# Three reorderings in a one-core decoder step: a residual addition at a stage boundary, the first scores of attention, and the cache blocks' maximum and exponential

### Which function is being tuned?

```
a   = rmsnorm(h) ; z = a @ w_in                      # one input projection
o_r = retention(q_r, k_r, v_r)                       # 4 heads, chunks of 128 tokens
o_l = softmax((q_lat.c_kv + q_pe.k_pe) * scale) @ c_kv   # latent attention, 4 heads, causal / over the cache
h   = h + concat(norm(o_r) * silu(g_r), o_l @ w_uv) @ w_out
u   = rmsnorm(h) @ w_up ; c = causal_conv3(u) ; h = h + (silu(c_g) * c_a) @ w_down
y   = rmsnorm(h)
```

### What was edited?

It has three parts; nothing is computed anew and no instruction is added but a branch of no consequence.

1. In attention, PE issues the long scores of item 0 ahead of the meta scores, and the meta scores of a head no longer wait until those of the head before are complete.
2. In the items up to 31, DVE makes the next item's row maximum ahead of the block's maximum, and ACT makes the third piece's copy and the next item's exponential ahead of the block's exponential. (From item 32 on ACT had that order already and DVE keeps the old one.)
3. At the seam, DVE does the last residual addition (tile 8) and the first low part of the feed-forward weights between the second and the third instruction of tile 6's token sums; the second low part comes after tile 6's `norm.lo` and ahead of the normalisation of tile 8. `token_sums` is cut in two functions for that.

```
@@ scalar, attention
                         for part in range(2):
                             empty(act, place["keys", k, part], copy)
-                        if block_at(k, 0) is not None:
-                            block_exp(block_at(k, 0))
                         empty(act, place["keys", k, 2], copy)
...
                     if k + 1 < NI:
                         exp_part(k + 1)
-                    if k >= PAGES and block_at(k, 0) is not None:
+                    if block_at(k, 0) is not None:
                         block_exp(block_at(k, 0))
                     if k < PAGES:
                         turned(k)
@@ vector, attention
-                    if block_at(k, 0) is not None:
+                    if k >= PAGES and block_at(k, 0) is not None:
                         block_max(block_at(k, 0))
                     if block_at(k, 2) is not None:
                         take_part(block_at(k, 2))
                     if k + 1 < NI:
                         max_part(k + 1)
+                    if k < PAGES and block_at(k, 0) is not None:
+                        block_max(block_at(k, 0))
@@ tensor, attention
                         out = block_b[:, 0, h * META:(h + 1) * META]
-                        if h:
-                            pe.wait_ge(S["meta"], h)
                         score(out, h, q, slice(NS, T0)).then_inc(S["meta"], 1)
...
+                score_part(0)
                 meta_part()
-                score_part(0)
                 fill(0)
@@ vector, output projection: sums_begin is the first half of token_sums
+    def sums_begin(dve, j):
         dve.wait_ge(first_kept, FIRST_TILES)
         dve.wait_ge(norm.hi_out, 2 * j + 2)
         dve.tensor_tensor(t_raw[:, 0, :, a:b], low, firsts[:, :, a:b], ALU.subtract).then_inc(t_first, 1)
         dve.tensor_copy(t_raw[:, 2, :, a:b], high).then_inc(t_set, 1)
+    def sums_rest(dve, j):
         dve.wait_ge(t_set, 3 * done + 1)
...
-                if j == NT - 1:
+                norm.norm(dve, j)
+                if j == NT - 2:
                     break
-                norm.norm(dve, j)
@@ vector, feed-forward part
                 op_vector(dve)
+                sums_begin(dve, NT - 3)
+                add_rows(dve, 2 * NT - 1)
                 lo_part(0, 0)
+                sums_rest(dve, NT - 3)
+                norm.lo(dve, NT - 3)
+                lo_part(0, 1)
                 norm.norm(dve, NT - 1)
-                lo_part(0, 1)
                 lo_part(0, 2)
```

More of the change, by code:

```diff
@@ L2035, in keep_rows, with add_rows, sums_begin @@
         sp.dma_start(h_rows[col0(j):col0(j) + rows(j), :], h_all[0:rows(j), j, :]).then_inc(h_stored, 16)
+    def add_rows(dve, i):
+        g, j = divmod(i, NT)
+        n = rows(j)
+        dve.wait_ge(ready, i + 1)
+        dve.wait_ge(loaded[i % 3], need[i])
+        dve.tensor_tensor(h_all[0:n, j, g * 512:(g + 1) * 512], banks[0:n, i % 4, :], xt[0:n, i % 3, :],
+                          ALU.add).then_inc(added, 1)
     def token_sums(dve, j):
+        sums_begin(dve, j)
+        sums_rest(dve, j)
+    def sums_begin(dve, j):
         r0, r1, a = second_rows(j)
         b = a + r1 - r0
-        done = j - FIRST_TILES + 1
         dve.wait_ge(first_kept, FIRST_TILES)
@@ L2045, in token_sums, with sums_rest @@
         dve.tensor_copy(t_raw[:, 2, :, a:b], high).then_inc(t_set, 1)
+    def sums_rest(dve, j):
+        r0, r1, a = second_rows(j)
+        b = a + r1 - r0
+        done = j - FIRST_TILES + 1
+        low, high = norm.bank(j, 0)[:, :, r0:r1], norm.bank(j, 1)[:, :, r0:r1]
         dve.wait_ge(t_set, 3 * done + 1)
@@ L2133, in vector @@
             g, j = divmod(i, NT)
-            n = rows(j)
             if i == 2:
                 par_part()
[L2137 to L2140, removed]
+            add_rows(dve, i)
             if g:
@@ L2197, in output_projection @@
     done = OpDone(norm, ready, added, h_stored, t_first, t_set, t_pad)
-    return done, token_sums, sync, scalar, gpsimd, vector, tensor
+    return done, add_rows, sums_begin, sums_rest, token_sums, sync, scalar, gpsimd, vector, tensor
 def conv_ffn(kit, x, y, xs, xp, ident, xh, xl, xh_at, xl_at, par, h_rows, a_rows, ys, yp, room):
@@ L2250, in conv_ffn @@
         banks = kit.ps(c, "ff", 8)
-        op, token_sums, op_sync, op_scalar, op_gpsimd, op_vector, op_tensor = output_projection(
+        op, add_rows, sums_begin, sums_rest, token_sums, op_sync, op_scalar, op_gpsimd, op_vector, op_tensor = output_projection(
             kit, c, x, xs, xp, xh, xl, room, ident, par, h_rows, banks)
```

### Where does the old version spend its time?

How to read it: one execution, slowest core, us unless ns; L and a number is a source line. 1 busy time by engine, 2 the same in 40 slices (tenths; PEclk the granted TensorE clock), 3 DMA queues, 4 the chain that set the end, 5 groups by cost and what they waited for, 6 DMA issues and landing times. The chain is left out here.

```text
span 1474.8 us, 26470 instructions
## 1 busy us (share of the span) xinstructions
PE 1427.4 (97%) x9555; PEld 1224.5 (83%) x9555; DVE 786.2 (53%) x1398; ACT 600.5 (41%) x1334; POOL 378.5 (26%) x514
## 2 busy tenths in 40 slices
PE   6999999999999999989999999999999999999997
PEld 6987877766866777768889899999999999788886
DVE  5512200054534444441377656666666676699867
ACT  6420111133444445530245544454454454444454
POOL 1236631020042242222003443344334432000000
PEclk9999999999989999999999999999999999999999
DMA  7421233163333343251323133323322335756864
GB/s 264 147 105 44 103 110 134 63 202 115 115 111 101 90 128 89 73 154 50 120 86 100 51 108 114 100 85 114 98 80 92 114 114 194 279 181 208 263 198 172
DMA packets 144175, 186.98 MB, mean 127 GB/s; under 512 B 23300, under 2 KB 90677, under 8 KB 143895
## 3 DMA queue, kind: packets, MB, share of 16 engines
q1 hardware_dynamic: 139278, 175.88, 37.1%
q0 software_dynamic: 4800, 9.84, 2.4%
HBM read 149.42 MB, written 36.19 MB: 126 GB/s over the span
## 5 line engine op out<-in xcount | busy, mean ns | idle before, releaser
L3039 PE MATMUL p_ff<-s_ff_th,s_ff_rhi 128*128 128x266 f32 x640 | 183.2, 286 | 1.0 <-ACT s_ff_u L2621 0.8
L3041 PE MATMUL p_ff<-s_ff_tl,s_ff_rhi 128*128 128x266 f32 x640 | 183.1, 286 | 0.0
L3042 PE MATMUL p_ff<-s_ff_th,s_ff_rlo 128*128 128x266 f32 x640 | 182.9, 286 | 0.0
L3039 PE MATMUL p_ff<-s_xh,s_ff_rhi 128*128 128x266 f32 x608 | 175.8, 289 | 5.2 <-DVE s_ff_rlo L2809 2.7
L3041 PE MATMUL p_ff<-s_xl,s_ff_rhi 128*128 128x266 f32 x608 | 174.8, 287 | 0.0
L3042 PE MATMUL p_ff<-s_xh,s_ff_rlo 128*128 128x266 f32 x608 | 174.5, 287 | 0.0
L118 PE MATMUL p_ip<-s_ip_hi,s_xh 128*128 128x512 f32 (+2 forms) x400 | 149.0, 372 | 4.1 <-DVE s_xl L216 4.1
L120 PE MATMUL p_ip<-s_ip_hi,s_xl 128*128 128x512 f32 (+2 forms) x400 | 148.0, 370 | 0.0
L119 PE MATMUL p_ip<-s_ip_lo,s_xh 128*128 128x512 f32 (+2 forms) x400 | 147.9, 370 | 0.0
L3039 PEld LDWEIGHTS p_ff<-s_xh,s_ff_rhi 128*128 128x128 f32 x608 | 115.7, 190 | 14.3 <-DVE s_ff_rlo L2809 6.1
L3039 PEld LDWEIGHTS p_ff<-s_ff_th,s_ff_rhi 128*128 128x128 f32 x640 | 120.8, 189 | 1.4 <-issue 1.3
(11 more groups left out here) (334 smaller groups left out, 3071.9 us busy)
## 6 DMA issues: line engine op xcount, KB each, us to landing
s_ff_raw<-in_w_up SPq DMA_DIRECT2D x44, 512.0 KB, 5.0
s_fd_lanes<-in_w_down SPq DMA_DIRECT2D x77, 256.0 KB, 3.7
s_fd_lanes<-a_rows SPq DMA_DIRECT2D x66, 256.0 KB, 3.5
a_rows<-s_ff_cv SPq DMA_DIRECT2D x22, 512.0 KB, 3.0
s_ff_scr<-in_w_down SPq DMA_DIRECT2D x11, 1024.0 KB, 5.9
s_pages<-in_cache_kv_latent SPq DMA_DIRECT2D x68, 128.0 KB, 2.1
s_ip_raw<-in_w_in SPq DMA_DIRECT2D x4, 2048.0 KB, 9.0
s_pages<-in_cache_kv_latent POOLq DMA_DIRECT2D x60, 128.0 KB, 2.4
```

Source lines behind the costliest of these rows:

```text
L3039: pe.matmul(out, rhi[:, s, ks_], hi_cols(k), start=first and k == 0, stop=False, skip_group_check=True)
L3041: pe.matmul(out, rhi[:, s, ks_], lo_cols(k), start=False, stop=False, skip_group_check=True)
L3042: mm = pe.matmul(out, rlo[:, s, ks_], hi_cols(k), start=False, stop=last and k == 3, skip_group_check=True)
```

### How long did it take before?

| what | value |
|---|---|
| time, median of 3 runs | 1473.81 us (1473.71 to 1475.09) |
| the profiled execution's own time | 1476.62 us |
| its span, first to last instruction | 1474.8 us |
| PE busy | 1427.4 us (97%), weight loads 1224.5 us (83%) |
| DVE, ACT, POOL busy | 786.2 us (53%), 600.5 us (41%), 378.5 us (26%) |
| granted TensorE clock, mean | 0.989 |
| attention, output projection, feed-forward part begin at about | 419, 646, 763 us of the span |

### What did the forecast say?

PE was taken as the bound (97% busy). Gains of 2.8 at attention's start, 2.4 in the block items and 2.7 at the seam sum to 7.9 us: 1473.8 - 7.9 = 1465.9 us, range 1463.8 to 1468.

### Did it help?

New time over old: 0.9939, so faster.

The changed kernel took 1464.09 us (median of 6 runs, 1462.23 to 1467.47) beside 1473.76 us for the kernel before (6 runs, 1470.82 to 1477.52). The ratio is 0.9939, 95% interval 0.9923 to 0.9955, so it is 9.0 us faster, 7 to 11. The forecast was 7.9 us. The profiled execution took 1467.47 us, 9.15 less than that of before, with a span of 1465.8; PE was busy for 1422.4 us (97%), 5.0 us less.

The account below looks back on a forecast made before the run.

Parts of the forecast that it names:

- Part 1, 2.8 forecast: Attention's start: long scores first and no waits between meta heads bring PE's page transposes sooner, 2.8 us gained.
- 2.6 us of wide matmuls now stand where twelve thin ones stood: Attention's start: reason for taking 2.8 us, near the best end of 3.7; long scores at full rate take 2.6 us.
- Part 2, 2.4 forecast: Block items below 32: PE's waits for page pieces' copies go, 2.7 us less 0.3 lost, so 2.4 us gained.
- The 2.7: Inside attention: PE's waits for ACT's copies of page pieces, 2.7 us in 6 pieces, all expected to go.
- The 0.3 for the copy in item 4: Item 4, with nine blocks: PE waits for ACT's copy of the turned probabilities, about 0.3 us later.
- Part 3, 2.7 forecast: The seam: the first low part comes sooner, PE starts 2.1 us sooner, and 2.7 us is gained in the end.
- 1.7 for the half-rate stretch: Behind the seam: 3.4 us at half rate expected to go as well, worth 1.7 us.
- 0.5 more idle: Ahead of group 2: PE, 3.3 us ahead, stands 0.5 us more there, as the weights' chain comes 2.8 us sooner.
- The clock stays at half rate at attention's start: Rival at attention's start: the first term gives only 0.5 us, total time 1468.2 us; chance 0.17.
- The seam's gain is eaten: Rival at group 2: PE comes sooner but stands for its weights, seam gives 0, time 1468.6 us; chance 0.10.
- attention's gain is hidden: Rival at the output projection: PE waits for its weights or the ring has another late reader; 1471.1 us; chance 0.08.
- The slower case: Rival in seven block items: turned probabilities' copy queues behind exponentials, 11.8 us lost, time 1480.1 us; chance 0.04.

Follow-up runs that it names:

- e9: The changed kernel run once more, with nothing altered: 1464.56 us, ratio 0.9938 to the kernel before.
- e5: On the kernel before, only ACT's reordering: the block's exponential behind the third page piece's copy and the next item's exponential; 1467.09 us in one run.
- e3: On the kernel before, only the seam's reordering of DVE work (last residual addition and low parts sooner): 1471.71 us, ratio 0.9987.
- e2: On the kernel before, only the reordering on DVE and ACT in items up to 31: 1468.71 us, ratio 0.9974.
- e7: On the kernel before, only the waits between meta heads taken away, meta scores still first: 1471.86 us, ratio 0.9993.
- e11: The changed kernel with the waits between meta heads put back, long scores still first: 1465.12 us, ratio 0.9947 to the kernel before.
- e1: On the kernel before, only the long scores ahead of the meta scores and no waits between meta heads: 1469.43 us, ratio 0.9977.

### Why was the prediction right, and where it was not?

The time was right to 1.8 us (1464.1 for 1465.9) and the gain to 1.1 (9.0 for 7.9), but in part by luck: the terms missed by 1.6, 1.0 and 0.9 us, not all one way, and some 2 us of the gain came with the clock. The spans follow the clock: over the 161 repeated runs of the study, with each kernel's own mean taken out, 0.001 more of granted clock goes with 1.07 us less. Brought to one clock in that way, part 1 alone is worth 1.2 us, part 2 3.7, part 3 1.7, each to within 0.9, and all three 6.8 (12 runs, after and e9). The measured 9.0 us hold some 2 more because the changed kernel's runs had 0.9931 in the mean and those of before 0.9913.

- **Part 1, 2.8 forecast, 1.2 at equal clock.** The step that failed is "2.6 us of wide matmuls now stand where twelve thin ones stood". The long scores did run at full rate, in all five traces with part 1, and the 4.42 us agree with the 4.4 forecast. But the clock fell behind them, in the first profile at the page transposes, and the 10.0 us at half rate that I read as the old order's price are 3.3 in other executions of that order (the table). The Trainium skill says ("TensorE: Matmul & The Clock Gate", Part 1) that how much of a ramp is cold varies from run to run; the traces agree: one code had 3.2 and 10.3 us at half rate at the start of attention (after, e9). I cited that and still priced a single profile. Page 0's transposes did not wait for a load.
- **Part 2, 2.4 forecast, 3.4 by the trace.** That is above the upper end that it was given, 2.8. The mechanism held in all seven items, but both terms were mis-sized, one against the other. The 2.7 added the idle times that rows show, and a row's us overlap the next row. In item 8 from the first turned transposes to the next scores took 482.72 - 481.10 = 1.62 us before and takes 479.45 - 478.47 = 0.98: a gain of 0.64 where the row's idle time was 0.50. By such starts the waits that went were worth 4.1 us: 3.67 in items 8 to 28 and 0.46 in item 4. The 0.3 for the copy in item 4 was 0.70, on the copy named (PE idle for 0.78 us above), so the item lost 0.23 in sum.
- **Part 3, 2.7 forecast, 1.8 by the trace.** The start of PE was right: 2.1 forecast, 2.07 measured. The term "1.7 for the half-rate stretch" failed: of seven traces without part 3 two were at half rate at the seam (before and e5), of seven with it none, so at most part of it is the change's, and where it falls it costs 1.3 us (before) or 1.1 (e5). From PE's last transpose of the output projection to the end of the plain products of groups 0 and 1 took 49.5 us in every trace with part 3 and 51.3 without it, at full clock. The 0.2 between 2.07 and 1.8 is PE's wait for tile 8's split, forecast as 0.5. Ahead of group 2 I forecast 0.5 more idle; it was 0.42 to 1.31 in the traces with part 3 (1.06 in after, 0.44 in e3) beside 1.19.
- **The rivals.** "The clock stays at half rate at attention's start" did not come as told, since the scores ran at full clock in every trace with part 1. But in e9's profile 10.3 us at half rate came behind them, 34.36 us, and cost 2.6 us against the changed kernel's first profile; so its length is drawn by the execution and not set by the code. "The seam's gain is eaten" is refuted by e3's trace, where PE stands only 0.44 us ahead of group 2 (its times alone, 0.1 to 3.7 us, would hardly do it), and "attention's gain is hidden" by e2's time. The slower case, a copy behind the exponentials, is real in item 4 and nowhere else: 0.70 us, of which copy first gives back 0.57, not 1.7 in each of seven.

**What stays open.** Whether the waits between the meta heads lower the clock. Kernels without them had 0.9932 in the mean of 54 runs, with them 0.9914 in 107, in either order of the scores (0.9933 and 0.9929 without; 0.9914 and 0.9916 with). The seven traces without them have 36 us at half rate at the start of attention, the seven with them 65. That would be the missing 2 us. But I put the runs in these groups only afterwards. e7 (0.9921, beside 0.9913) and e11 (0.9921 with the waits, beside e9's 0.9925 without) speak against it. The kernel before itself had 0.9918, 0.9913 and 0.9902 in its three groups of runs, each on another chip. And the mean clock holds half rate elsewhere too: the output projection, from PE's first product there to its last transpose, took 111.8 us in e1 and e9 and 115.9 in before and after, and the change touches only its end.

### What carries over to other kernels?

What one profile shows at half rate may be a draw: compare several executions before its cost goes into a sum. Price a wait of PE from start to start of the matmuls around it, not by the idle time in the row. When a queue is reordered so that a later copy goes first, look down that queue for the next copy PE wants in the same item; it can go ahead as well.

### What was not expected of the hardware?

Most of the runs' scatter goes with the granted clock. The kernel before ran from 1469.63 to 1480.15 us at mean clocks between 0.986 and 0.995; the standard deviation of its span is 2.46 us, and 1.40 with the clock taken out. Half rate costs less than half its length: 6.7 us of it cost 2.5 us at the start of attention, and 3.4 cost 1.3 at the seam (before, against e1 and e2), where I had forecast 1.7. The runs give the same price: 0.001 of clock over 1465 us is 2.9 us at half rate, for 1.07 us of time. PE's waits cost 0.14 to 0.22 us more than the idle time that their rows show (item 8: 0.64 for 0.50; item 16: 0.98 for 0.79).
